# Counting each engine's lead across a whole tile when a batch's value rows are divided between TensorE and VectorE

## The chip, the cores and the metric

The kernel runs on one core of one Trainium2 chip. The metric is the device time of one execution in microseconds (us), as the median of several runs. TensorE is called PE in the profile, VectorE is DVE, ScalarE is ACT, GpSimd is POOL and SyncE is SP.

## What is computed

One decoder layer for 1024 prompt tokens and 32 sample tokens: a front part (projections, windowed attention, memory attention, a chunked MLP, gates and an output projection), and then for every token a retrieval among 16384 experts (PEER). The experts' part is the one that this case is about:

```python
def one(xb):                                   # a tile of 128 tokens
    q = (xb @ wq).reshape(t, PEER_HEADS, 2, PEER_HALF)
    s = jnp.einsum('thpd,pkd->thpk', q, sub)
    sv, si = lax.top_k(s, PEER_TOPK)
    ...                                        # e: 8 heads x 16 experts of each token, g: their weights
    a = jax.nn.gelu(jnp.einsum('td,thkd->thk', xb, pu[e]), approximate=False)
    return jnp.einsum('thk,thkd->td', g * a, pv[e])
```

Each token so reads 128 rows of `pu` and 128 rows of `pv`, of 1024 float32 numbers each.

## The kernel before

**Tiles and batches.** The prompt has 8 tiles of 128 tokens (tile 0 to 7). The 128 chosen experts ("slots") of a tile are taken in 32 batches of NB = 4 slots. The sample tokens are tile 8, packed into 8 batches. So there are 264 batches; batch n belongs to tile n // 32. For each batch POOL issues four gathers of `peer_u` rows into `u_ring` and four of `peer_v` rows into `v_ring`; each ring holds two batches. A gather moves 512 KB.

**A step.** The kernel is a written-out list of steps, one for each batch (`STEPS`), and all engines walk through it in the same order. In step n

- DVE makes the first two dot products of batch n (L1951), then `weigh(n - 1)`: the four coefficients of batch n-1 (L1961), and those value rows of batch n-1 that are DVE's, added straight into `h_buf` (L1965). Then it makes the other two dot products of batch n, and then its part of the step's front units.
- ACT makes diagonal matrices of the coefficients (L1576), one for each row that PE takes, does its part of the units, and the GELU of batch n (L1593). In tiles 0 to 3 that GELU stands behind the step's units, in later tiles ahead of them.
- PE does its part of the step's units first, and then the rest of the value rows of batch n-1: each is a product of the diagonal matrix with the gathered rows, accumulated in PSUM (L1361; the profile counts 4 matmuls for one row).

So each of the four value rows of a batch is done either by DVE (a "DVE row") or by PE (a "PE row"). `ON_VECTOR[n]`, read by `on_vector(n)`, tells how many of batch n are DVE's; batch n-1's rows are worked on in step n, and it is `rows[n]` of the planner that sets them.

**Front units.** The front part of the next group of tiles (groups are tile 0, tiles 1 to 3, tiles 4 to 8) is cut into units: `turn` (transposes, L991 on PE, copied out at L1648 on DVE), `chunk` (L1028), `chunk_norm` (L1662), `block` (L1008), `scores`, `exps`, `divide`, `probs`, `mix` (attention: L1097, L1103, L1113, L1121 on PE; L1693, L1717, L1735 on DVE; L1444, L1467 on ACT), `gate` (L1259, L1264), `out` (L1274), `turn_h` (L1285 on PE, L1825 on DVE), `query` (L1308). Choosing the experts of the next tile is `keys`, `first`, `second`, `best`, `found`, `experts`, nearly all on DVE. A PSUM bank of a unit is free again when DVE or ACT has read it; four banks rotate among the units.

**The planner.** `spread_out` (L309) puts the units of the next group's front part into the steps of the present group. For each step it keeps `load`, the estimated microseconds of PE and of DVE in this step (from a table of costs, with `DOTS` = 5.6 us for the dots on DVE, 1.95 us for a PE row, 1.35 us for a DVE row), starting from `over`, what the step before had beyond `room`. Units are added while the better engine split stays under `room` + 1.5; then `best_split` (L300) tries each number of DVE rows and takes the one with the smaller of the two engines' maxima. If not all units fit, `room` grows by 0.1 and all is done again. The number of DVE rows feeds back through `over` into where units go.

Of the kernel before, what the change touches and what calls it, by code (L numbers as in the profile page):

```python
# [63 lines left out]
NB = 4  # L64
# [65 lines left out]
def batch_in_tile(batch):  # L130
    return batch - BATCHES * tile_of(batch)
# [177 lines left out]
def spread_out(units, first, others):  # L309

    steps = len(others)
    room = 10.0
    while True:
        out, rows, where = [[] for _ in range(steps)], [0] * steps, {}
        over, n, at = [0.0, 0.0], 0, iter(units)
        u = next(at, None)
        for n in range(steps):
            load = [over[0], over[1] + DOTS]  # L320
# [1867 lines left out]
```

How the kernel before makes its waits and increments, by code:

```python
    def settle(self):  # L594
        if self.last:
            self.eng.wait_ge(*self.last)
# [216 lines left out]
            def load_x(x):  # L813
                n, g = feed(x), group_of(x)
                before, _ = x_before(n)
                if before is not None:
                    sp.wait_ge(f_mm, upto("turn", before, 1))
                if g:
                    sp.wait_ge(f_mm, upto("nturn", GROUP_TILES[g - 1][-1], 1))
                    sp.wait_ge(h_squared, GROUP_TILES[g - 1][-1] + 1)
                    for k in range(1, MOST):
                        sp.wait_ge(h_stored[k], h_stores(g - 1, k))
                send(x_buf[0:width(x), XBUF[n], :], t["x"][x * P:x * P + width(x), :], x_in[XBUF[n]])
# [1 line left out]
            def load_mem(m):  # L825
                n = 1 + m
                before, _ = x_before(n)
                if before is not None:
                    sp.wait_ge(f_mm, upto("turn", before, 1))
                send(x_buf[:, XBUF[n], :], t["mem"][m * P:(m + 1) * P, :], x_in[XBUF[n]])
# [1 line left out]
            def values(x):  # L832
                if x == PTILES - 1:
                    sp.wait_ge(*gone("values", x))
                    send(t["v_prompt"], v_nat[:, x % 4, :], stored)
                elif x == PTILES:
                    sp.wait_ge(*gone("values", x))
                    send(t["v_sample_new"], v_nat[0:SAMPLE, x % 4, :], stored)
# [6 lines left out]
            def mem_k(m):  # L845
                sp.wait_ge(*gone("mem_k", m))
                send(t["mk_out"][m * P:(m + 1) * P, :], mk_nat[:, m, :], mem_stored)
```

## Time and profile before

| | us |
|---|---|
| median of 3 runs | 3424.83 (3423.95 to 3428.5) |
| the profiled execution, its time | 3424.06 |
| its span, first to last instruction | 3421.8 |
| PE busy / DVE busy in the span | 2905.8 / 2480.4 |
| ACT busy / POOL busy | 706.0 / 2089.0 |

The profiled execution lies 0.8 us below the median; 2.3 us of its time lie around the span. The page gives the busy time of each engine, its course in 40 slices of 85.5 us, the granted clock of TensorE and the rate of the DMAs. The timelines used further down have one engine's instructions in order of time: start, duration, line, operation, the tiles written and read, and how many instructions are merged in the row. In brackets stands how long the engine was idle before the row and what ended that.

### The profile page before, as it was taken

The numbers are of one execution on the slowest core, as the hardware profiler recorded it, in microseconds if no ns is written. First come the engines' busy times: TensorE is split into PE (matmuls) and PEld (weight loads), VectorE is DVE, ScalarE is ACT, GpSimd is POOL, SyncE is SP. The second block draws the span as 40 slices with busy tenths as digits, with TensorE's granted clock in tenths as the row PEclk, the third lists the DMA queues.
The fourth block names the chain that finished last, engine by engine and source line by source line (L and its number), as shares of the span: only waits on it lengthen the run. The fifth ranks groups of instructions, "written<-read, shape, count | busy, mean of one in ns | idle before, by whom it ended". The sixth has DMA issues, their size and how long they took to land.

```text
span 3421.8 us, 31672 instructions
## 1 busy us (share of the span) xinstructions
PE 2905.8 (85%) x9539; PEld 1652.0 (48%) x9539; DVE 2480.4 (72%) x5839; ACT 706.0 (21%) x1803; POOL 2089.0 (61%) x2130
## 2 busy tenths in 40 slices
PE   8989899999998879999999977777777777878776
PEld 5866555454575446777736733333233323333331
DVE  1266886678878887989889976667666667777764
ACT  2231411023213421111102121112111211221111
POOL 0033553336656666666666677777777777777775
PEclk9999899999899977999999999898989899898987
DMA  7767788999989999999999999999999999999997
GB/s 286 278 259 263 282 327 323 331 342 367 369 293 369 372 409 409 409 410 403 372 403 407 407 409 409 409 409 408 399 409 409 406 395 409 404 402 397 408 404 313
DMA packets 359848, 1273.83 MB, mean 372 GB/s; under 512 B 37532, under 2 KB 41392, under 8 KB 359664
## 3 DMA queue, kind: packets, MB, share of 16 engines
q0 software_dynamic: 304624, 1108.16, 83.0%
q1 hardware_dynamic: 55056, 163.66, 12.9%
q8 instruction: 78, 1.28, 0.2%
q14 instruction: 90, 0.74, 0.1%
HBM read 1260.92 MB, written 11.73 MB: 372 GB/s over the span
## 4 chain that ended last, share of the span: by engine, by line
PE 34%; POOL 21%; DMA 20%; DVE 14%; issue 9%; ACT 2%; DVEq 0%; POOLq 0%; SPq 0%; ACTq 0%
DMA v_ring_sb<-peer_v,i_all_sb 16%; POOL u_ring_sb L2055 11%; POOL v_ring_sb L2067 10%; PE ps L1361 9%; PE ps L1008 5%; PE ps L1259 5%; DVE u_ring_sb L1951 5%; PE ps L1308 4%; DVE h_buf_sb L1965 3%; PE ps L1264 3%; DMA u_ring_sb<-peer_u,i_all_sb 2%; PE ps L1274 2%; DMA v_ring_sb<-peer_v,i_packed_sb 2%; PE ps L1028 1%; ACT area_sb L1444 1%
## 5 line engine op out<-in xcount | busy, mean ns | idle before, releaser
L1361 PE MATMUL ps<-v_ring_sb,diag_sb 128*128 128x512 f32 x2756 | 1398.6, 663 | 367.6 <-DMA v_ring_sb<-peer_v,i_all_sb 347.8
L2055 POOL DMA_INDIRECT u_ring_sb<-peer_u,i_all_sb x1024 | 1012.4, 989 | 811.7 <-DVE u_ring_sb L1951 353.2
L1951 DVE SCALAR_TENSOR_TENSOR u_ring_sb<-u_ring_sb,ps 128x1024 f32<-128x1024 f32 x1056 | 1255.2, 1217 | 314.6 <-DMA u_ring_sb<-peer_u,i_all_sb 278.1
L2067 POOL DMA_INDIRECT v_ring_sb<-peer_v,i_all_sb x1024 | 1008.7, 985 | 466.1 <-issue 274.1
L1361 PEld LDWEIGHTS ps<-v_ring_sb,diag_sb 128*128 128x128 f32 x2756 | 567.4, 212 | 1134.0 <-issue 665.1
L1965 DVE SCALAR_TENSOR_TENSOR h_buf_sb<-v_ring_sb,c_sb,h_buf_sb 128x1024 f32<-128x1024 f32 x335 | 430.7, 1286 | 154.2 <-DMA v_ring_sb<-peer_v,i_all_sb 123.3
L1576 ACT ACTIVATE diag_sb<-ident_sb,c_sb 128x128 f32<-128x128 f32 x689 | 225.2, 391 | 1298.6 <-DVE c_sb L1961 1289.9
L1259 PE MATMUL ps<-xnT_sb,w_ring_sb 128*128 128x256 f32 (+3 forms) x1280 | 330.5, 412 | 4.7 <-DVE h_buf_sb L1985 2.8
L1259 PEld LDWEIGHTS ps<-xnT_sb,w_ring_sb 128*128 128x128 f32 x1280 | 235.6, 192 | 95.5 <-issue 16.2
L1308 PE MATMUL ps<-xnT_sb,w_ring_sb 128*128 128x384 f32 (+3 forms) x896 | 215.7, 403 | 1.1 <-issue 1.1
L1308 PEld LDWEIGHTS ps<-xnT_sb,w_ring_sb 128*128 128x128 f32 x896 | 160.2, 190 | 56.6 <-issue 3.7
L1008 PE MATMUL ps<-xnT_sb,w_ring_sb 128*128 128x256 f32 (+3 forms) x688 | 176.2, 417 | 0.0
L1264 PE MATMUL ps<-feats_sb,w_ring_sb 128*128 128x384 f32 (+3 forms) x640 | 170.4, 409 | 1.8 <-DVE area_sb L1801 1.8
L1593 ACT ACTIVATE gelu_sb<-act_sb 128x4 f32<-128x4 f32 x264 | 53.9, 204 | 494.4 <-DVE u_ring_sb L1951 493.8
L1008 PEld LDWEIGHTS ps<-xnT_sb,w_ring_sb 128*128 128x128 f32 x688 | 128.0, 194 | 48.5 <-issue 6.3
L1264 PEld LDWEIGHTS ps<-feats_sb,w_ring_sb 128*128 128x128 f32 x640 | 117.0, 190 | 43.2 <-DVE area_sb L1801 2.9
L1526 ACT ACTIVATE area_sb<-ps,gate_b_sb 128x256 f32<-128x256 f32 (+2 forms) x96 | 45.8, 478 | 335.2 <-PE ps L1259 316.1
L1961 DVE TENSOR_TENSOR c_sb<-gelu_sb,g_all_sb 128x4 f32<-128x4 f32 x256 | 42.3, 165 | 98.1 <-ACT gelu_sb L1593 65.5
L1274 PE MATMUL ps<-w_ring_sb,area_sb 128*128 128x512 f32 (+1 forms) x256 | 111.4, 593 | 2.2 <-issue 2.2
L1801 DVE SCALAR_TENSOR_TENSOR area_sb<-area_sb,ps 128x256 f32<-128x256 f32 (+2 forms) x64 | 27.5, 429 | 83.2 <-PE ps L1264 78.1
L1951 DVE DVE_READ_ACCUMULATOR u_ring_sb<-u_ring_sb,ps 128x1 f32 x1056 | 87.2, 83 | 0.0
L1274 PEld LDWEIGHTS ps<-w_ring_sb,area_sb 128*128 128x128 f32 (+1 forms) x256 | 45.7, 180 | 66.0 <-issue 65.9
(278 smaller groups left out, 2272.7 us busy)
## 6 DMA issues: line engine op xcount, KB each, us to landing
w_ring_sb<-w_d SPq DMA_DIRECT2D x28, 1536.0 KB, 10.4
w_ring_sb<-w_q SPq DMA_DIRECT2D x10, 2048.0 KB, 14.6
u_ring_sb<-peer_u,i_all_sb POOLq DMA_INDIRECT x1024, 13.1
v_ring_sb<-peer_v,i_all_sb POOLq DMA_INDIRECT x1024, 13.4
w_ring_sb<-w_b SPq DMA_DIRECT2D x7, 2048.0 KB, 14.2
w_ring_sb<-w_out SPq DMA_DIRECT2D x4, 2048.0 KB, 17.5
feats_sb<-x SPq DMA_DIRECT2D x13, 512.0 KB, 14.3
u_ring_sb<-w_d SPq DMA_DIRECT2D x4, 1536.0 KB, 6.6
```

Of the source, the lines that this page charges most:

```text
L1008: last = mm(bank("block", g, n, s)[:, 0:W], w[:, c, :], xnT[:, c, C], start=c == 0, stop=c == DC - 1)
L1259: last = mm(bank("gate", g, i, j, s)[:, 0:W], w[:, c, :], xnT[:, c, C], start=c == 0, stop=c == DC - 1)
L1264: last = mm(bank("proj", g, i, j, s)[:, 0:W], w[:, DC + c, :], feats[:, branch + c, C], start=c == 0, stop=c == BC - 1)
L1274: last = mm(bank("out", x, half)[0:R, :], merged[:, c, W], w[:, c, :], start=c == 0, stop=c == DC - 1)
L1308: last = mm(bank("query", g, n, s)[:, 0:W], w[:, c, n % 4 * P:(n % 4 + 1) * P], xnT[:, c, C], start=c == 0, stop=c == DC - 1)
L1361: last = mm(ps[0:M, half, :], diag[:, n % 2, j, 0:M], v_ring[:, n % 2, j, half * 512:(half + 1) * 512], start=opens, stop=closes)
L1576: A.add(fn(diag[:, (n - 1) % 2, j, 0:M], (ident if M == P else idents)[:, :], ACT.Copy, scale=c4[:, (n - 1) % 2, j:j + 1]), diags, TENSOR_ ...
L1593: A.add(fn(gelu4[:, n % 2, :], act4[:, n % 2, :], ACT.Gelu), gelus, n + 1)
L1951: V.add(v.scalar_tensor_tensor(u, u, 1.0, n2_cur[:, :], ALU.mult, ALU.mult, accum_out=act4[:, n % 2, j:j + 1]), dots, NB * n + j + 1)
L1965: V.add(v.scalar_tensor_tensor(h_buf[:, x % 2, :], v_ring[:, n % 2, j, :], c4[:, n % 2, j:j + 1], h_buf[:, x % 2, :], ALU.mult, ALU.add), ...
L2055: g.indirect_dma_start(u_ring[:, n % 2, j, :], None, t["peer_u"], index(n, j)).then_inc(u_in[n % 2][j], 16)
L2067: g.indirect_dma_start(v_ring[:, n % 2, j, :], None, t["peer_v"], index(n, j)).then_inc(v_in[n % 2][j], 16)
```

## The change

```diff
-        over, n, at = [0.0, 0.0], 0, iter(units)
+        over, ahead, n, at = [0.0, 0.0], [0.0, 0.0], 0, iter(units)
...
-            rows[n] = best_split(*load, first + n - 1)[1]
+            own = [load[k] - over[k] + ahead[k] for k in range(2)]
+            rows[n] = best_split(*own, first + n - 1)[1]
+            ahead = [own[0] + (NB - rows[n]) * TENSOR_ROW, own[1] + rows[n] * VECTOR_ROW]
+            ahead = [a - min(ahead) for a in ahead]
             ends = [load[0] + (NB - rows[n]) * TENSOR_ROW, load[1] + rows[n] * VECTOR_ROW]
             over = [max(0.0, e - room) for e in ends]
```

Where before each step divided its rows by its own load and what the step before had over `room`, it now divides them by its own work and by `ahead`: how much more one engine has been given than the other, summed from the start of the group. Nothing is computed otherwise; the sum of a token's rows only takes another order. No instruction but DVE rows (L1965), PE rows (L1361) and their diagonals (L1576) changes its number. In all 335 DVE rows become 321 and 721 PE rows become 735. By tile:

| tile | batches whose number of DVE rows changes, from and to | DVE rows more or fewer |
|---|---|---|
| 0 | 5: 0 to 4; 6: 0 to 3; 11: 2 to 1; 24: 1 to 4; 29: 1 to 4; 30: 1 to 4 | +15 |
| 1 | 34: 2 to 4; 36: 1 to 0; 38: 3 to 2; 39: 3 to 4; 40: 1 to 0; 41: 1 to 0; 42: 3 to 2; 43 and 44: 3 to 4; 60: 4 to 2 | -2 |
| 2 | nine batches from 74 to 94 by one row each | -1 |
| 3 | 97: 3 to 2; 98: 3 to 4; 99: 2 to 1; 117: 4 to 1; 118 and 119: 1 to 2; 125: 2 to 1 | -3 |
| 4 to 7 | 25 batches by one row each: 24 from 1 to 0, one (198) from 1 to 2 | -23 |

26 units also change their step by one: `chunk` 7 and 8 and three of the `chunk_norm`s go from steps 36 to 38 to steps 35 to 37, four `block`s one step earlier and one later between 37 and 48, and thirteen `query`s and three units of tile 4's first choice of experts one step earlier between 115 and 126. On SP one load of weights (`w_b`) so comes to stand ahead of the store of tile 0's output. POOL's order is the same.

DVE in steps 5 to 6, from the rows of batch 4 to the scores of tile 1. L1965 are DVE rows, L1961 the coefficients, L1951 the dots, L1693 the scores. Before:

```order
L1965 SCALAR_TENSOR_TENSOR h_buf_sb<-v_ring_sb,c_sb,h_buf_sb 128x1024 x4
L1951 SCALAR_TENSOR_TENSOR u_ring_sb,act_sb<-u_ring_sb,ps 128x1024 x4
L1961 TENSOR_TENSOR c_sb<-gelu_sb,g_all_sb 128x4
L1951 SCALAR_TENSOR_TENSOR u_ring_sb,act_sb<-u_ring_sb,ps 128x1024 x2
L1840 MAX sv_sb<-key_scores_sb 128x8 x4
L1843 MAX_INDEX sif_sb<-sv_sb,key_scores_sb 128x8 x4
L1845 MATCH_REPLACE rest_sb<-sv_sb,key_scores_sb 128x128 x4
L1693 SCALAR_TENSOR_TENSOR area_sb<-bias_sb,ps 128x256 x8
```

and now (the line numbers are 3 higher in the changed file):

```order
L1968 SCALAR_TENSOR_TENSOR h_buf_sb<-v_ring_sb,c_sb,h_buf_sb 128x1024 x4
L1954 SCALAR_TENSOR_TENSOR u_ring_sb,act_sb<-u_ring_sb,ps 128x1024 x4
L1964 TENSOR_TENSOR c_sb<-gelu_sb,g_all_sb 128x4
L1968 SCALAR_TENSOR_TENSOR h_buf_sb<-v_ring_sb,c_sb,h_buf_sb 128x1024 x4
L1954 SCALAR_TENSOR_TENSOR u_ring_sb,act_sb<-u_ring_sb,ps 128x1024 x2
L1843 MAX sv_sb<-key_scores_sb 128x8 x4
L1846 MAX_INDEX sif_sb<-sv_sb,key_scores_sb 128x8 x4
L1848 MATCH_REPLACE rest_sb<-sv_sb,key_scores_sb 128x128 x4
L1696 SCALAR_TENSOR_TENSOR area_sb<-bias_sb,ps 128x256 x8
```

Four DVE rows (batch 5) now stand ahead of the scores.

PE in steps 29 to 33, from the last queries of group 1 to the last transposes for group 2. Before, three batches' PE rows (x6 are three rows here) lie between the queries and the transposes, and after the first transposes:

```order
L1308 MATMUL ps<-xnT_sb,w_ring_sb 128x384 x88
L1361 MATMUL ps<-v_ring_sb,diag_sb 128x512 x6
L1295 MATMUL ps<-ws_T_smp_sb,ident_sb 128x128 x8
L1361 MATMUL ps<-v_ring_sb,diag_sb 128x512 x6
L1324 MATMUL ps<-subT_sb,area_sb 128x128 x4
L991 MATMUL ps<-ident_sb,feats_sb 128x128 x24
L1361 MATMUL ps<-v_ring_sb,diag_sb 128x512 x6
L991 MATMUL ps<-ident_sb,feats_sb 128x128 x8
L991 MATMUL ps<-ident_sb,feats_sb 128x32 x8
L1361 MATMUL ps<-v_ring_sb,diag_sb 128x512 x8
```

and now:

```order
L1311 MATMUL ps<-xnT_sb,w_ring_sb 128x384 x88
L1298 MATMUL ps<-ws_T_smp_sb,ident_sb 128x128 x8
L1327 MATMUL ps<-subT_sb,area_sb 128x128 x4
L994 MATMUL ps<-ident_sb,feats_sb 128x128 x24
L1364 MATMUL ps<-v_ring_sb,diag_sb 128x512 x6
L994 MATMUL ps<-ident_sb,feats_sb 128x128 x8
L994 MATMUL ps<-ident_sb,feats_sb 128x32 x8
L1364 MATMUL ps<-v_ring_sb,diag_sb 128x512 x8
```

The PE rows of batches 29 and 30 are gone from PE and stand on DVE.

PE in steps 35 to 38, from `chunk` 6 (and in the first row of the second piece `chunk` 7) to the rows of batch 37. Before:

```order
L1028 MATMUL ps<-w_ring_sb,xnT_sb 128x512 x8
L1361 MATMUL ps<-v_ring_sb,diag_sb 128x512 x4
L1324 MATMUL ps<-subT_sb,area_sb 128x128 x4
L1028 MATMUL ps<-w_ring_sb,xnT_sb 128x512 x8
L1361 MATMUL ps<-v_ring_sb,diag_sb 128x512 x4
L1028 MATMUL ps<-w_ring_sb,xnT_sb 32x512 x8
L1361 MATMUL ps<-v_ring_sb,diag_sb 128x512 x6
L1008 MATMUL ps<-xnT_sb,w_ring_sb 128x256 x8
L1361 MATMUL ps<-v_ring_sb,diag_sb 128x512 x8
```

and now:

```order
L1031 MATMUL ps<-w_ring_sb,xnT_sb 128x512 x16
L1327 MATMUL ps<-subT_sb,area_sb 128x128 x4
L1031 MATMUL ps<-w_ring_sb,xnT_sb 32x512 x8
L1364 MATMUL ps<-v_ring_sb,diag_sb 128x512 x12
L1011 MATMUL ps<-xnT_sb,w_ring_sb 128x256 x8
L1011 MATMUL ps<-xnT_sb,w_ring_sb 128x288 x8
L1364 MATMUL ps<-v_ring_sb,diag_sb 128x512 x8
```

The two rows of batch 34 are gone, `chunk` 7 and 8 stand one step earlier, and the rows of batches 35 and 36 (2 and 4) stand behind each other.

## Rows read from the trace of the kernel before

**Rows 1.** The page: busy time; granted clock and DMA rate in 40 slices

```profile
PE 2905.8 (85%) x9539; PEld 1652.0 (48%) x9539; DVE 2480.4 (72%) x5839; ACT 706.0 (21%) x1803; POOL 2089.0 (61%) x2130
...
PEclk9999899999899977999999999898989899898987
...
GB/s 286 278 259 263 282 327 323 331 342 367 369 293 369 372 409 409 409 410 403 372 403 407 407 409 409 409 409 408 399 409 409 406 395 409 404 402 397 408 404 313
```

**Rows 2.** Stages: stretch, length, busy time of each engine, granted clock, DMA share, GB/s

```profile
336.40:445.40 109.00, 94.79 (x358) 57.66 (x356) 89.24 (x204) 46.23 (x135) 61.81 (x59) 0.89 0.82 293
458.90:680.20 221.30, 219.96 (x656) 123.62 (x655) 144.05 (x236) 17.56 (x37) 88.81 (x91) 1.00 0.89 324
...
1187.00:1982.00 795.00, 742.33 (x2839) 510.11 (x2840) 694.52 (x1464) 137.54 (x332) 532.53 (x526) 0.93 1.02 401
1982.00:3300.00 1318.00, 993.43 (x2154) 422.03 (x2153) 930.72 (x2477) 256.94 (x694) 970.74 (x1010) 0.90 1.02 405
```

**Rows 3.** Timeline of PE, steps 34 to 38: `chunk`, rows, `block`

```profile
854.52 3.60 PE L1361 MATMUL ps<-v_ring_sb,diag_sb 128*128 128x512 f32 x8
...
865.04 5.42 PE L1361 MATMUL ps<-v_ring_sb,diag_sb 128*128 128x512 f32 x12
870.29 3.62 PE L1008 MATMUL ps<-xnT_sb,w_ring_sb 128*128 128x256 f32 x16
...
877.52 9.94 PE L1361 MATMUL ps<-v_ring_sb,diag_sb 128*128 128x512 f32 x16 [3.62 <-ACT diag_sb L1576]
```

**Rows 4.** Timelines of DVE and of PE, steps 25 and 26: `turn_h`, rows, `query`

```profile
686.50 3.68 DVE L1825 TENSOR_TENSOR xnT_sb<-ps,norm_col_sb 128x512 f32<-128x512 f32 x6
...
692.87 5.46 DVE L1965 SCALAR_TENSOR_TENSOR h_buf_sb<-v_ring_sb,c_sb,h_buf_sb 128x1024 f32<-128x1024 f32 x4
```

```profile
695.72 5.65 PE L1308 MATMUL ps<-xnT_sb,w_ring_sb 128*128 128x384 f32 x17
```

**Rows 5.** Timelines of DVE and of PE, steps 6 to 8: attention of tile 1

```profile
343.93 0.16 DVE L1961 TENSOR_TENSOR c_sb<-gelu_sb,g_all_sb 128x4 f32<-128x4 f32 x1 [5.16 <-ACT gelu_sb L1593]
...
349.60 2.74 DVE L1693 SCALAR_TENSOR_TENSOR area_sb<-bias_sb,ps 128x256 f32<-128x256 f32 x8
...
365.90 0.17 DVE L1713 TENSOR_TENSOR row_sb<-row_sb 128x8 f32<-128x8 f32 x1 [4.51 <-ACT row_sb L1445]
```

```profile
350.40 3.48 PE L1103 MATMUL ps<-mkT_sb,feats_sb 128*128 128x256 f32 x8 [4.02 <-DVE area_sb L1693]
353.67 14.14 PE L1361 MATMUL ps<-v_ring_sb,diag_sb 128*128 128x512 f32 x32
368.69 1.97 PE L1113 MATMUL ps<-ident_sb,area_sb 128*128 128x128 f32 x16 [0.87 <-DVE area_sb L1717]
```

**Rows 6.** Timeline of PE, steps 12 to 14: end of the attention, first gates

```profile
445.67 2.02 PE L1139 MATMUL ps<-area_sb,mv_sb 128*128 128x128 f32 x16 [1.16 <-DVE area_sb L1730]
...
458.49 5.40 PE L1259 MATMUL ps<-xnT_sb,w_ring_sb 128*128 128x384 f32 x16 [1.35 <-DVE feats_sb L1735]
```

**Rows 7.** Timelines of DVE and of PE, steps 30 to 32: transposes for group 2

```profile
796.36 1.28 DVE L1965 SCALAR_TENSOR_TENSOR h_buf_sb<-v_ring_sb,c_sb,h_buf_sb 128x1024 f32<-128x1024 f32 x1 [1.15 <-DMA v_ring_sb<-peer_v,i_all_sb]
...
803.03 3.67 DVE L1648 TENSOR_TENSOR xnT_sb<-ps,norm_col_sb 128x512 f32<-128x512 f32 x6
```

```profile
779.17 5.31 PE L1361 MATMUL ps<-v_ring_sb,diag_sb 128*128 128x512 f32 x12
...
803.86 1.94 PE L991 MATMUL ps<-ident_sb,feats_sb 128*128 128x128 f32 x8 [6.34 <-DVE xnT_sb L1648]
```

**Rows 8.** Timelines of PE and of POOL, step 61: attention of tile 6

```profile
1187.50 1.97 PE L1113 MATMUL ps<-ident_sb,area_sb 128*128 128x128 f32 x8 [9.79 <-DVE feats_sb L1735]
```

```profile
1187.11 0.94 POOL L2055 DMA_INDIRECT u_ring_sb<-peer_u,i_all_sb  x1 [4.51 <-DVE u_ring_sb L1951]
```

**Rows 9.** Timeline of PE, step 99: `gate` units of group 2

```profile
1646.27 4.12 PE L1259 MATMUL ps<-xnT_sb,w_ring_sb 128*128 128x288 f32 x16 [2.81 <-DVE h_buf_sb L1985]
```

**Rows 10.** Waits in us from 1982 to 3300: engine, line, releaser, total, times, longest

```profile
PE ps L1361 <- DMA v_ring_sb<-peer_v,i_all_sb: 324.5, 122, 5.3
```

## The prediction

> **What bounds the kernel now.** The page comes first, and in it the DMA rates by slice. From slice 14 (1197 us) on nearly all show 400 to 410 GB/s, before that 259 to 373 [rows 1]. A gather moves 512 KB and a batch has eight, so 4.19 MB at 409 GB/s are 10.25 us for a batch: the later part of the kernel can't be faster than its DMAs, whatever PE and DVE do. The table of stages says the same: DMA share 1.02 from 1187 us on, and there PE and DVE have idle time of their own [rows 2]. So what the change can win or lose, it wins or loses ahead of 1187 us, and a microsecond there goes on to the end in full, since the bytes behind it stay as many.
>
> Ahead of 1187 us PE is the busiest (90% and more), but not alone in every stretch. In the gates (458.9 to 680.2) it works 219.96 of 221.3 us: PE's own queue is the bound there. In the attention (336.4 to 445.4) it works 94.79 of 109 us and DVE 89.24 [rows 2]: the two wait for each other in turn, and ACT stands between. The timelines of the places that change show which of them a row would move, and that I read for each place: whose wait ends last just before the next unit starts.
>
> **The price of a row.** On PE two rows take 3.60 us and three 5.42 [rows 3], so 1.8 us each; on DVE four take 5.46 us [rows 4], so 1.37 each. Where PE's queue is the bound, a row given to DVE wins 1.8 us; where PE waits for DVE, it costs 1.37 us.
>
> **Tile 0, batches 5 and 6 (+4 and +3 DVE rows), steps 6 and 7.** In step 6 DVE waits 5.16 us for the GELU, whose place in ACT's queue is behind PE's units; only then come the coefficients, the rows, two dots, the key work and the scores. PE waits 4.02 us for the first scores to be read [rows 5]. The four rows of batch 5 stand behind DVE's wait and ahead of the scores, so nothing hides them: all of DVE is 5.5 us later. The three rows of batch 6 (4.1 us) fall into the 4.51 us in which DVE waits for the exponentials [rows 5] and are free. PE's next step, the transposes at 368.69, waits for DVE's division, and did so before by only 0.87 us; the 14.14 us of PE rows ahead of it (eight rows, seven of which go) are no longer anyone's bound [rows 5]. The chain GELU, rows, scores, exponentials, division, transposes is the path: **+5.4 us** (5.5, less 0.1 from shorter diagonals and rounding). What follows is the same alternation with unchanged rows, so it shifts as a whole. Bounds: -0.9 if the rows could hide (PE's wait of 0.87 gone), +5.5.
>
> **Batch 11 (-1), step 12.** PE gets 1.8 us more where it waits 1.16, so it is 0.6 late; DVE is 1.4 early, and PE's wait for it of 1.35 [rows 6] shrinks to nothing while PE's own 0.6 stays: about **-0.6 us** (bounds -1.4, +0.6).
>
> **Batch 24 (+3), step 25.** `turn_h` on DVE ends at 690.2 and now 4.1 us later, 694.3. PE's queries start at 695.72 behind three PE rows [rows 4], which go; they wait for DVE until 694.4: **-1.3 us** (bounds -5.4, +4.1). DVE stays 4.1 us late for a while, but behind it come long waits for PE.
>
> **Batches 29 and 30 (+3 each), steps 30 and 31.** DVE has 8.2 us more ahead of the copies of the transposes at 803.03. The only wait on that way is 1.15 us for a gather [rows 7], which goes. PE already waited 6.34 us for those copies [rows 7]; the six rows that it loses were no cover for anything else, and it now waits some 17 us more in all. `chunk` 4 can start only behind all transposes. **+7.1 us** (bounds 0, if the DMAs at this place were the limit anyway, and +8.2).
>
> **Tile 1, batches 34 to 44 (as many rows more as fewer) with the units moved.** PE is the bound here except for its wait of 3.62 us at 877.52 [rows 3]. I walked through both engines' queues with the durations of the trace. Now, after the two rows of batch 35, no unit is left in front of the four rows of batch 36, for which DVE gives the coefficients at 868.3: it does two rows more (2.7 us) and a `chunk_norm` (1.75 us) ahead of them. PE, through with its units at 862.2, waits 6.7 us there and no longer at 877.52. When both orders have made `block` 2-11-0 and the rows of batch 38, the old one stands at 903.9 and the new at 904.6. The rest, batches 39 to 44, adds and takes away three PE rows each. So +0.7. The four rows behind the old wait took 9.94 us where the clock was low and four normally take 7.1; if a wait of twice the length brings the same again, +3.5. I take the middle, **+2.1 us** (bounds -1, +6).
>
> The Trainium skill, on the page "TensorE: Matmul & The Clock Gate" (Part 1), says that the array runs at half rate by default and that only activity releases it; of itself that rule speaks against taking rows from a PE that waits. The 9.94 us row behind a wait agrees with it. By the rule the new waits at 359, 781 and 862 would each cost the same 2.8 us, and the sum would be 8.4 us higher, less what is in it; that is the fourth case below.
>
> **Batch 60 (-2), step 61.** PE waits 9.79 us for DVE's copy, POOL 4.51 us for DVE's dots [rows 8]; both behind the four rows of batch 60, of which two (2.8 us) go. PE has to do them (3.6 us) between its transposes, which leaves it 0.5 us late by 1195. From here the DMAs count: they restart with POOL, up to 2.8 us earlier. **-2 us** (bounds -2.8, +0.5).
>
> **Tiles 2 and 3.** Most batches change by one row and back, where the DMAs run at 409. At step 99 PE waits 2.81 us for DVE [rows 9], which has one row more: **+1.4**. The rows given to PE at batches 117 to 125 (+2 in sum, 3.6 us) stand in a stretch at 1.02 DMA share, and are at most partly seen: **+0.5** (bounds 0, +3.6).
>
> **Tiles 4 to 7 (23 PE rows more).** PE waited 324.5 us for gathers here [rows 10]; 23 rows at 1.8 us are 41 us, in 25 of 132 batches, each with 10.25 us for at most four rows (7.1 us). Nothing at this price; what hides it is PE's wait for the gather, and if that were gone a row would cost 1.8 us. 0 (bounds 0, +3). The load of `w_b` that SP now sends ahead of the store of tile 0: nothing waits for the store before tile 2. 0.
>
> **The sum.** 5.4 - 0.6 - 1.3 + 7.1 + 2.1 - 2.0 + 1.4 + 0.5 = +12.6 us. Against the profiled execution, 3424.06 + 12.6 = 3436.7; the median of the runs is 0.8 higher, so **3437.5 us**. This case's own range is 3430 to 3444.
>
> **The rivals.**
>
> *PE's queue is the bound everywhere ahead of 1187 us.* For it: PE 2905.8 us busy against DVE's 2480.4 [rows 1], and the gates. Then tile 0 wins 15 x 1.8 = 27 us, batch 60 gives back 3.6 and tiles 2 and 3 four rows, 7.2: 3424.8 - 16 = 3409. Against it: at five of the six places in tile 0 PE waits for DVE or ACT just there [rows 5 to 7]. The Trainium skill, "Perfetto Trace Analysis" (Identifying the Most-Contended Engine), warns that matmul busy time isn't a measure of how loaded TensorE is and wants weight-load time beside it, which is 48% here; the trace agrees that PE's 85% hides waits. Chance 0.13.
>
> *The late DVE of steps 30 to 32 is hidden by the DMAs.* They run at 367 to 369 GB/s in that slice and the one behind [rows 1]; if their backlog sets the pace from 784 to 820 us, the 7.1 goes: +5.5, 3430. Against it: only 1.15 us of wait for a gather stand on the way. Chance 0.2, together with other small sums within 0.2%.
>
> *Clock.* The new waits let the granted clock fall at three more places: +12.6 + 6 to 8 = 3445. It decides if PE's rows behind a wait take 9.9 instead of 7.1 us for four. Chance 0.12.
>
> *The late tiles become PE's.* If the 23 rows were seen, up to +41: 3475. It needs PE to be busy when gathers land, which rows 10 denies. Chance 0.02.
>
> *The change doesn't do what it says.* It should even out the engines, but its `ahead` credits DVE with time that the table thinks free and that is a wait in truth (for the GELU in step 6). That is no case apart, it is why I forecast a loss.
>
> **How the numbers follow.** The forecast has 0.53. A measurement of this kernel can tell about 0.2% (6.8 us) from no change, so same is 3418 to 3431.6. Faster: 0.13, and 0.01 from others: 0.14. Same: 0.2. Slower: 0.53 + 0.12 + 0.01 = 0.66. The range leaves out most of the fast case and the last: 3422 to 3447.
>
> **What would show it.** Right: the first scores' read (L1696 after) about 5.5 us later against the coefficients of batch 5, PE's wait there 9 us or more; copies at L1651 7 us later against the start of step 30, with PE idle over 12 us before; queries of group 1 starting 1 us nearer to the end of `out`; DMA share after 1187 us unchanged and steps of 10.2 us in tiles 4 to 7. Wrong: batch 5's rows starting ahead of the GELU's wait, or DVE idle between batch 30's rows and the copies; a start of step 34 earlier than before. If step 34 is 11 us later and the end isn't, the DMA reasoning failed.

## The result

| | before | after |
|---|---|---|
| median, runs on one chip (us) | 3424.39 (3422.84 to 3428.5) | 3442.34 (3441.68 to 3446.01) |
| the profiled execution, its time / its span | 3424.06 / 3421.8 | 3441.68 / 3439.9 |

The changed kernel is slower: ratio 1.0053, 95% interval 1.0035 to 1.007, or +17.9 us. 3437.5 was forecast, with 3422 to 3447 as the range, and slower as the likeliest outcome. Medians and ratios count fast runs alone; three executions of 5982 to 7187 us, beside the run that gives batch 60 two DVE rows, are left out.

### The profile page after: what moved, and what is told of

Read it like the earlier page. It is cut to its first block, busy times and chain, and to the rows that moved or that the text cites. A ratio compares the mean times of both kernels' runs of the same rounds, so it can differ in the third digit from the quotient of the medians.

```text
span 3439.9 us, 31756 instructions
## 1 busy us (share of the span) xinstructions
PE 2918.1 (85%) x9595; PEld 1662.5 (48%) x9595; DVE 2461.5 (72%) x5825; ACT 709.2 (21%) x1817; POOL 2071.7 (60%) x2130
## 3 DMA queue, kind: packets, MB, share of 16 engines
q1 hardware_dynamic: 55056, 163.66, 12.8%
## 4 chain that ended last, share of the span: by engine, by line
PE 40%; DMA 20%; POOL 18%; DVE 12%; issue 8%; ACT 2%; DVEq 0%; SPq 0%; POOLq 0%; ACTq 0%
DMA v_ring_sb<-peer_v,i_all_sb 15%; PE ps L1364 11%; POOL u_ring_sb L2058 9%; POOL v_ring_sb L2070 8%; PE ps L1262 7%; PE ps L1311 6%; PE ps L1011 6%; DVE u_ring_sb L1954 4%; PE ps L1267 3%; DVE h_buf_sb L1968 3%; DMA u_ring_sb<-peer_u,i_all_sb 2%; PE ps L1277 2%; DMA v_ring_sb<-peer_v,i_packed_sb 2%; PE ps L1031 1%; ACT area_sb L1447 1%
## 5 line engine op out<-in xcount | busy, mean ns | idle before, releaser
L1954 DVE SCALAR_TENSOR_TENSOR u_ring_sb<-u_ring_sb,ps 128x1024 f32<-128x1024 f32 x1056 | 1255.4, 1217 | 398.9 <-DMA u_ring_sb<-peer_u,i_all_sb 355.4
L2058 POOL DMA_INDIRECT u_ring_sb<-peer_u,i_all_sb x1024 | 1000.4, 977 | 848.5 <-DVE u_ring_sb L1954 388.7
L1364 PEld LDWEIGHTS ps<-v_ring_sb,diag_sb 128*128 128x128 f32 x2812 | 577.0, 211 | 1124.4 <-issue 695.7
L1968 DVE SCALAR_TENSOR_TENSOR h_buf_sb<-v_ring_sb,c_sb,h_buf_sb 128x1024 f32<-128x1024 f32 x321 | 412.6, 1285 | 95.2 <-DMA v_ring_sb<-peer_v,i_all_sb 62.1
L1954 DVE DVE_READ_ACCUMULATOR u_ring_sb<-u_ring_sb,ps 128x1 f32 x1056 | 87.3, 83 | 0.0
```

The costliest lines, as they stand in the source:

```text
L1364: last = mm(ps[0:M, half, :], diag[:, n % 2, j, 0:M], v_ring[:, n % 2, j, half * 512:(half + 1) * 512], start=opens, stop=closes)
L1954: V.add(v.scalar_tensor_tensor(u, u, 1.0, n2_cur[:, :], ALU.mult, ALU.mult, accum_out=act4[:, n % 2, j:j + 1]), dots, NB * n + j + 1)
L1968: V.add(v.scalar_tensor_tensor(h_buf[:, x % 2, :], v_ring[:, n % 2, j, :], c4[:, n % 2, j:j + 1], h_buf[:, x % 2, :], ALU.mult, ALU.add), ...
L2058: g.indirect_dma_start(u_ring[:, n % 2, j, :], None, t["peer_u"], index(n, j)).then_inc(u_in[n % 2][j], 16)
```

## The profile after

The page, beside [rows 1]:

```profile
PE 2918.1 (85%) x9595; PEld 1662.5 (48%) x9595; DVE 2461.5 (72%) x5825; ACT 709.2 (21%) x1817; POOL 2071.7 (60%) x2130
...
PEclk9999799998999987999999988899989898989987
...
GB/s 303 274 263 261 272 315 325 328 336 336 368 293 359 383 396 410 409 410 405 377 403 407 384 387 409 409 409 409 409 409 409 408 403 405 408 390 409 406 396 320
```

DVE has 19 us less work, as 14 rows at 1.37 us say, and PE 12 us more, where 14 rows at 1.8 us would be 25; neither tells where 18 us went. Slices 22 and 23 (1892 to 2064 us) do: 384 and 387 GB/s, where before stood 407 to 409. The stages, beside [rows 2], each taken over the same steps (stretch, length, busy time of PE, PEld, DVE, ACT, POOL, granted clock, DMA share, GB/s):

```profile
333.40:444.90 111.50, 82.00 (x321) 52.26 (x320) 96.66 (x210) 44.34 (x129) 63.03 (x59) 0.80 0.81 288
459.80:682.40 222.60, 221.26 (x660) 124.37 (x659) 144.11 (x237) 18.80 (x38) 87.54 (x90) 1.00 0.88 321
1195.50:2000.00 804.50, 747.85 (x2862) 514.12 (x2863) 689.06 (x1459) 138.60 (x336) 530.78 (x523) 0.93 1.01 396
2000.00:3318.00 1318.00, 1023.70 (x2234) 436.75 (x2233) 904.38 (x2458) 263.18 (x714) 959.17 (x1013) 0.90 1.02 406
```

In the attention PE does 12.8 us less and DVE 7.4 us more than before, and the stage is 2.5 us longer: PE only waits longer there. The last stage is as it was (405 GB/s before, 406 now).

To see where the time goes, I take the start of a step as the start of its first dot (L1951 before, L1954 after) in DVE's timeline, and subtract before from after. The kernel does nothing different ahead of step 5, and is 2.8 us early at step 1 by chance; the runs further down are between 3.3 us earlier and 1.7 us later than before at step 5. Behind that, the difference grows by:

| steps | what changed there | forecast | measured |
|---|---|---|---|
| 1 to 11 | batches 5, 6 | +5.4 | +3.7 |
| 11 to 15 | batch 11 | -0.6 | +1.2 |
| 15 to 30 | batch 24 | -1.3 | +1.4 |
| 30 to 34 | batches 29, 30 | +7.1 | +7.3 |
| 34 to 60 | rows and units of 34 to 48 | +2.1 | +0.4 |
| 60 to 65 | batch 60 | -2.0 | +2.1 |
| 65 to 113 | tile 2, start of tile 3 | +1.4 | -1.4 |
| 113 to 129 | batches 117 to 125, queries moved | +0.5 | +6.8 |
| 129 to the end | tiles 4 to 7 | 0 | -0.4 |
| sum (of unrounded rows) | | +12.6 | +20.9 |

20.9 less the 2.8 of chance is 18.1, the difference of the two spans within 0.1. So the medians say +17.9 and a profile counted from step 1 says 20.9; a single trace is not better than 3 us in its total.

How far its parts can be trusted shows in four traces with the same steps and rows up to batch 116, batch 60 of one of them left aside: the changed kernel and the runs below that put back batch 60, put back batches 117 to 125, and move the GELU. Counted from step 5, the first row is +3.93 to +3.95 in each, and the rows from step 11 to 60 agree within about 0.4 us. The row from 60 to 65 is +2.1, +2.3 and +2.4 in the three with two DVE rows at batch 60. Behind that it is worse: from 65 to 113 the four give -1.4, 0.0, +2.0 and -1.1, so that row shows nothing of 1 or 2 us, and from 113 to 129 the two that are alike there give +6.8 and +5.5.

## Where the time went, read in the trace

**Step 6.** DVE and PE after, beside [rows 5]:

```profile
340.93 0.16 DVE L1964 TENSOR_TENSOR c_sb<-gelu_sb,g_all_sb 128x4 f32<-128x4 f32 x1 [5.16 <-ACT gelu_sb L1596]
341.20 5.46 DVE L1968 SCALAR_TENSOR_TENSOR h_buf_sb<-v_ring_sb,c_sb,h_buf_sb 128x1024 f32<-128x1024 f32 x4
...
352.17 2.74 DVE L1696 SCALAR_TENSOR_TENSOR area_sb<-bias_sb,ps 128x256 f32<-128x256 f32 x8
...
361.79 4.07 DVE L1968 SCALAR_TENSOR_TENSOR h_buf_sb<-v_ring_sb,c_sb,h_buf_sb 128x1024 f32<-128x1024 f32 x3
```

```profile
352.98 3.78 PE L1106 MATMUL ps<-mkT_sb,feats_sb 128*128 128x256 f32 x8 [9.59 <-DVE area_sb L1696]
```

The wait for the GELU is the same 5.16 us, the four rows stand behind it, and the scores are read 11.24 us behind the coefficients instead of 5.67: 5.6 us later. PE waits 9.59 us instead of 4.02. That is the step as forecast, to 0.1 us.

**Step 26.** PE behind `turn_h`, beside [rows 4]:

```profile
693.66 1.94 PE L1288 MATMUL ps<-ident_sb,feats_sb 128*128 128x128 f32 x8 [10.23 <-DVE xnT_sb L1828]
696.60 28.96 PE L1311 MATMUL ps<-xnT_sb,w_ring_sb 128*128 128x384 f32 x80 [1.01 <-issue]
```

Against the start of step 15 the queries begin 1.2 us nearer than before (696.6 less 695.7, less the 2.1 us by which step 15 is late), the -1.3 of the forecast. But the same 80 matmuls take 28.96 us, where they took 25.96. The granted clock of that stretch is the reason (after, then before):

```profile
696.60:725.50 28.90, 28.90 (x81) 16.79 (x82) 18.40 (x36) 2.06 (x5) 13.44 (x13) 0.90 0.90 324
```

```profile
695.70:721.70 26.00, 26.00 (x83) 15.38 (x82) 13.50 (x30) 2.06 (x5) 12.08 (x12) 1.00 0.91 329
```

PE is busy all the time in both, at 1.00 of the clock (2.4 GHz) before and 0.90 after; in its first 5.4 us after, from 696.60 to 702.00, the clock was 0.50 (1.2 GHz). But there was a wait before the change too, of 6.05 us, and a low clock behind it. It fell on other work, the three rows of batch 24 that stood between the transposes and the queries:

```profile
687.33 1.94 PE L1285 MATMUL ps<-ident_sb,feats_sb 128*128 128x128 f32 x8 [6.05 <-DVE xnT_sb L1825]
689.07 6.82 PE L1361 MATMUL ps<-v_ring_sb,diag_sb 128*128 128x512 f32 x12
```

These rows took 6.82 us, where three take 5.42 [rows 3], at 0.77 of the clock. Now they are gone from PE, PE waits 10.23 us, and the queries stand in their place behind the wait.

**Steps 30 to 32.** PE behind the first transposes, beside [rows 7]:

```profile
786.12 0.60 PE L994 MATMUL ps<-ident_sb,feats_sb 128*128 128x128 f32 x4
804.12 1.97 PE L994 MATMUL ps<-ident_sb,feats_sb 128*128 128x128 f32 x8 [17.40 <-DVE ps L1946]
```

Here PE stands idle for 17.4 us until DVE is through with its rows, and step 34 is 7.3 us later than step 30 was.

**Steps 61 to 64.** POOL, PE and DVE, beside [rows 8]:

```profile
1195.50 0.93 POOL L2058 DMA_INDIRECT u_ring_sb<-peer_u,i_all_sb  x1 [1.74 <-DVE u_ring_sb L1954]
1196.74 0.93 POOL L2058 DMA_INDIRECT u_ring_sb<-peer_u,i_all_sb  x1 [0.30 <-issue]
1202.25 0.94 POOL L2070 DMA_INDIRECT v_ring_sb<-peer_v,i_all_sb  x1 [4.58 <-PE ps L1364]
```

```profile
1195.89 1.97 PE L1116 MATMUL ps<-ident_sb,area_sb 128*128 128x128 f32 x8 [7.01 <-DVE feats_sb L1738]
1197.65 1.91 PE L1124 MATMUL ps<-ident_sb,area_sb 128*128 128x128 f32 x8
1199.36 4.34 PE L1364 MATMUL ps<-v_ring_sb,diag_sb 128*128 128x512 f32 x8
```

```profile
1225.85 1.28 DVE L1968 SCALAR_TENSOR_TENSOR h_buf_sb<-v_ring_sb,c_sb,h_buf_sb 128x1024 f32<-128x1024 f32 x1 [5.04 <-DMA v_ring_sb<-peer_v,i_all_sb]
```

POOL's first wait for DVE shrinks from 4.51 to 1.74 us: the 2.8 us that were forecast. But the two rows that PE now has stand behind its probabilities, at 1199.36, and the slots of `v_ring` are free only when they are done. POOL waits 4.58 us for that, and its gathers of values, which before went out right behind those of `peer_u`, are late. In step 64 DVE waits 5.04 us for the values of batch 63, whose gathers stand behind these in POOL's queue.

**Steps 122 to 127.** DVE's coefficients in steps 123 to 125 and PE's first rows at the end of the queries:

```profile
1953.00 0.17 DVE L1964 TENSOR_TENSOR c_sb<-gelu_sb,g_all_sb 128x4 f32<-128x4 f32 x1 [4.36 <-ACT gelu_sb L1596]
1963.76 0.21 DVE L1964 TENSOR_TENSOR c_sb<-gelu_sb,g_all_sb 128x4 f32<-128x4 f32 x1 [0.46 <-ACT gelu_sb L1596]
1978.43 0.16 DVE L1964 TENSOR_TENSOR c_sb<-gelu_sb,g_all_sb 128x4 f32<-128x4 f32 x1 [4.32 <-ACT gelu_sb L1596]
```

```profile
1989.61 5.65 PE L1364 MATMUL ps<-v_ring_sb,diag_sb 128*128 128x512 f32 x9 [7.85 <-ACT diag_sb L1579]
```

The four steps from 123 on (123 to 126), before and after (columns as in the stages):

```profile
1932.90:1972.20 39.30, 37.87 (x157) 29.10 (x156) 37.02 (x53) 5.37 (x16) 29.41 (x30) 1.00 1.03 409
```

```profile
1946.30:1992.70 46.40, 38.55 (x159) 30.55 (x158) 35.70 (x52) 5.44 (x17) 28.84 (x29) 0.93 0.88 331
```

The same four steps take 46.4 us instead of 39.3. Before, DVE does not wait for the GELU there, and the DMAs run at 409 GB/s. Now steps 115, 122 and 124 hold four units of `query` where they held three, and ACT copies them all ahead of the GELU. DVE waits for it and frees `u_ring` late, POOL waits 4.52 us for that at 1961.29 and again at 1986.72, where before its longest wait for DVE in these steps was 1.74, and the DMAs fall to 331 GB/s (352 in the first three steps). The kernel is 10.3 us later against before at step 126 than it was at step 113; 3.5 of them come back by step 129, and the 6.8 that are left stay to the end.

## The experiments

Unless said otherwise an edit overrides `ON_VECTOR` behind L421 and leaves the list of steps as it was. Step times are differences from the trace of before.

**Batch 5 alone.**

```diff
 STEPS, ON_VECTOR = build_steps()
+ON_VECTOR[5] = VECTOR_SETS[4]
```

> The kernel before with one difference: the four value rows of batch 5 are DVE's instead of PE's. Theory (DVE is late behind the GELU, its rows stand ahead of the scores): step 6 is 5.4 us longer, everything behind it up to 1187 us shifts as a whole, and the kernel is 5.4 us slower than before, 3429.8 us (ratio 1.0016). Rival (PE's queue is the bound here): 4 x 1.8 = 7.2 us faster, 3417.2. Second rival (the delay is given back by the DMAs' slack before 1187 us): step 6 longer, end within 1 us of before.

3425.38 us, ratio 1.0007 (0.9998 to 1.0016). Step 6 is 5.6 us longer and PE waits the same 9.59 us as in the changed kernel:

```profile
355.82 3.78 PE L1105 MATMUL ps<-mkT_sb,feats_sb 128*128 128x256 f32 x8 [9.59 <-DVE area_sb L1695]
```

1.2 us come back in step 10, 1.3 more by step 50, and the span is 4.1 us longer. The mechanism is as forecast, and the rival of PE's queue falls. The second rival, an end within 1 us of before, is not excluded by the medians, whose interval reaches 1; against it speak the one trace's starts of steps, 4.2 us late at step 25 and still 2.9 at step 50. What follows does not shift as a whole.

**Batches 29 and 30 alone.**

```diff
+ON_VECTOR[29] = ON_VECTOR[30] = VECTOR_SETS[4]
```

> The kernel before with one difference: batches 29 and 30 have four DVE rows instead of one. Theory: the copies of the transposes start 7.1 to 8.2 us later after the start of step 30, PE idles over 12 us ahead of its second transposes, step 34 starts 7.3 us later, and the end is 7.1 us later, 3431.5 us (ratio 1.0021). Rival (the DMAs set the pace here and hide a late DVE): step 34 at most 2 us later, the end the same. Rival (PE's queue is the bound): 10.8 us faster.

3430.29 us, ratio 1.0022 (1.0012 to 1.0031). Step 34 starts 7.1 us later against step 30, and PE waits as in the changed kernel:

```profile
800.49 1.97 PE L993 MATMUL ps<-ident_sb,feats_sb 128*128 128x128 f32 x8 [17.39 <-DVE ps L1945]
```

The largest single term of the sum is shown: the DMAs do not hide it, and PE's queue is not the bound.

**Batches 6, 11 and 24 alone.**

```diff
+for n, r in {6: 3, 11: 1, 24: 4}.items():
+    ON_VECTOR[n] = VECTOR_SETS[r]
```

> The kernel before with the changes of three batches of tile 0 only: 6 (0 to 3 DVE rows), 11 (2 to 1), 24 (1 to 4). By the prediction 0 - 0.6 - 1.3 = -1.9 us, 3422.9 for a kernel before of 3424.8 (ratio 0.9994). By the trace of the changed kernel, where PE's queries of step 26 took 29.0 us instead of 26.0 at a granted clock of 0.86 instead of 1.00 behind a wait of 10.2 us: batch 6 -0.4, batch 11 +1.2, batch 24 +1.8, together +2.6 us (ratio 1.0008) at the start of step 34, with the queries again at a low clock. Rival (PE's queue is the bound): 5 rows fewer on PE, 9 us faster.

3420.72 us, ratio 0.9995 (0.9985 to 1.0005): no difference. In the steps, batch 6 gives -0.4, batch 11 costs +0.9 and batch 24 +0.1, its queries at 0.94 of the clock:

```profile
695.01 27.68 PE L1310 MATMUL ps<-xnT_sb,w_ring_sb 128*128 128x384 f32 x80 [1.01 <-issue]
```

```profile
695.00:722.70 27.70, 27.69 (x82) 16.25 (x83) 18.48 (x37) 2.06 (x5) 13.44 (x14) 0.94 0.89 325
```

In six traces the 80 queries stand behind the same wait of 10.23 us: they take 27.68 us in this one and 28.94 to 29.10 in the other five (granted clock 0.89 or 0.90), and 25.96 before. So the queries pay 1.7 to 3.1 us there, and what they pay in one run doesn't say exactly what they pay in the next. The expectation from the trace was off by this term (+1.8, measured +0.1), the prediction by this one and by batch 11 (-0.6, measured +0.9).

**Batch 60, from both sides.** First the changed kernel with its four DVE rows back, then the kernel before with two.

```diff
+ON_VECTOR[60] = VECTOR_SETS[4]    # the changed kernel
```

> The changed kernel with one difference: batch 60 has four DVE rows, as before the change, instead of two. By the prediction (the two rows are worth 2 us of DVE's time) this is 2 us slower than the changed kernel, 3444.3 us (1.0058 of before). The rival, formed from the trace of the changed kernel: PE makes these two rows late, 4.3 us behind its probabilities; POOL, which waits 4.6 us for them at 1202 us, issues the gathers of values late, and step 64 pays 4.7 us. Then step 62 starts 2.7 us later than in the changed kernel, step 65 about 2 us earlier, and the end is 2 us earlier, 3440.4 us (1.0047).

```diff
+ON_VECTOR[60] = VECTOR_SETS[2]    # the kernel before
```

> The kernel before with one difference: batch 60 has two DVE rows instead of four. The prediction's term: -2.0 us. By the trace of the changed kernel and of the one with batch 60 put back: step 61 is 2.7 us shorter and step 64 4.7 us longer, because PE makes the two rows late and POOL's gathers wait for them; end +1 to +2 us, ratio 1.0003 to 1.0006. If steps 64 and 65 are as before, the term of -2 was right and the 4.7 us of the changed kernel have another cause.

With four rows in the changed kernel: 3442.41 us, 1.0058 (1.0044 to 1.0072), POOL waits 4.52 us for DVE as before, its gathers of values follow at once, DVE's wait in step 64 is 0.74 us, and step 65 starts 1.4 us earlier than in the changed kernel. With two rows in the kernel before, step 61 is 2.6 us shorter, and then:

```profile
1189.93 0.93 POOL L2069 DMA_INDIRECT v_ring_sb<-peer_v,i_all_sb  x1 [4.94 <-PE ps L1363]
```

```profile
1212.77 1.28 DVE L1967 SCALAR_TENSOR_TENSOR h_buf_sb<-v_ring_sb,c_sb,h_buf_sb 128x1024 f32<-128x1024 f32 x1 [4.72 <-DMA v_ring_sb<-peer_v,i_all_sb]
```

Step 64 is 4.3 us longer. By step 65 the two rows cost 1.4 us in the one pair of traces and 1.7 in the other, where a gain of 2 was forecast. What becomes of it behind that differs: the two traces with the changed steps stand within 0.1 us of each other again at step 73 and at step 113, so the 1.4 us of the first pair are made up, while in the second pair nothing comes back and the end is 3.6 us later against step 60. So the sign of the term up to step 65 is shown from both sides, its worth at the end is not. The medians (0.9994, 0.9984 to 1.0005, for the second) can't show so little; they speak against a large effect either way.

**Rows or moved units.** The kernel with the changed steps and the old rows, and the one with the old steps and the changed rows. The first overrides the 57 batches whose rows differ with the numbers of before, the second the same batches with the new ones.

> The changed kernel's steps (26 units one step earlier or later) with the rows of the kernel before. Theory: the units moved are the cause of the loss of steps 113 to 129 and rows make it smaller, so these steps lose 7 to 10 us here, with DVE waiting 4 us for the GELU in the steps of four queries, and the DMA rate under 350 GB/s in steps 123 to 127; tile 1's moves alone cost between -1 and +3; end 7 to 12 us later than before, 3432 to 3437 (ratio 1.002 to 1.0035). Rival (only rows matter, moves are free): within 1 us of before.

> The steps of the kernel before with all rows of the changed one: no unit moved. Theory (steps 113 to 129 lose by the moved units): these steps lose 0 to 3.6 us here instead of 6.8, tile 0 as in the changed kernel (+13.6 us from the start of step 1 to that of step 34), and the end is 3 to 5 us earlier than the changed kernel's, 3437 to 3439 (ratio 1.0037 to 1.0044). Rival (rows alone matter): the time of the changed kernel, 1.0053.

Moves alone: 3433.5 us, 1.0033 (1.0021 to 1.0046). Rows alone: 3436.2 us, 1.0037 (1.0024 to 1.005). In steps:

| steps | changed kernel | moves alone | rows alone |
|---|---|---|---|
| 34 to 60 | +0.4 | +1.1 | -2.2 |
| 60 to 113 | +0.7 | +3.3 | +3.3 |
| 113 to 129 | +6.8 | +7.9 | +0.5 |

Rows alone cost +0.5 us in steps 113 to 129, the term of the sum, though the traces can't tell it to better than about 1 us; the 13 queries and three units of the first choice that moved cost 7.9 by themselves, with DVE's waits of the changed kernel and a DMA rate, in the first three steps from 123 on, of 329 GB/s where the changed kernel has 352:

```profile
1937.40:1977.50 40.10, 35.47 (x155) 29.00 (x153) 29.66 (x42) 4.25 (x13) 24.15 (x24) 0.99 0.88 329
```

The two don't seem to add: 11.4 and 14.1 us of medians are 25.5, and the change has 17.9, but the intervals of the three ratios are too wide to show that, and the largest difference in the steps lies between 60 and 113, where the traces repeat badly. Of the 3.3 us that each has between steps 60 and 113 I can name 2.6 for rows alone (steps 60 to 65, batch 60); the rest stays open.

**Old rows at batches 117 to 125 in the changed kernel.**

```diff
+for n, r in {117: 4, 118: 1, 119: 1, 125: 2}.items():    # the changed kernel
+    ON_VECTOR[n] = VECTOR_SETS[r]
```

> The changed kernel with one difference: batches 117, 118, 119 and 125 have 4, 1, 1 and 2 DVE rows, as before the change; the units stay where the changed kernel has them. Steps 113 to 129 lose 7 us in the changed kernel. If the two rows more on PE there are the cause, the steps lose at most 1.5 us and the end is 5 us earlier, 3437.3 us (1.0038 of before). If the queries and first choices that stand one step earlier are the cause, the steps lose the same 7 us (within 1) and the time is that of the changed kernel, 3442.3 (1.0053).

3449.63 us, 1.0069 (1.0053 to 1.0085): worse than the changed kernel, and both expectations missed. With four DVE rows in step 118, which now holds two parts of the first choice of tile 4, DVE is late for the coefficients' diagonals, PE waits and runs slower behind it:

```profile
1913.88 7.09 PE L1366 MATMUL ps<-v_ring_sb,diag_sb 128*128 128x512 f32 x12 [3.31 <-ACT diag_sb L1581]
```

Three rows take 7.09 us there instead of 5.42 [rows 3]. Step 118 alone is 4.5 us longer than before, and just as much in the run with moves alone, which has the same rows there; in the changed kernel it is 0.3 longer. Steps 113 to 129 lose 9.7 us instead of 6.8. (It was 4.7 us later than the changed kernel at step 2 already, by chance, and 7.9 at step 113, so its total says less than its steps.) So the rows that the change took from DVE there repair a part of what the moved units break.

**The GELU's place.** ACT alone is changed:

```diff
+                queries = [u for u in units if u[0] == "query"]
+                early = n is not None and 118 <= n <= 125 and len(queries) > 1
                 for u in units:
+                    if early and u == queries[1]:
+                        expert(n)
                     if u[0] in DO:
                         DO[u[0]](*u[1:])
-                if n is not None and not ahead:
+                if n is not None and not ahead and not early:
                     expert(n)
```

> The changed kernel with one difference on ACT: in steps 118 to 125 the GELU of the batch stands ahead of the step's second query copy instead of behind the last one. No unit and no row moves, PE's and DVE's orders are the changed kernel's. Theory (a query moved one step earlier is one more copy ahead of the GELU, DVE waits for it, and the gathers that DVE frees start late): DVE's waits of 2.5, 2.4, 4.4 and 4.3 us for the GELU fall under 1 us, the DMA rate in steps 123 to 126 is over 390 GB/s, and steps 113 to 129 lose at most 2 us instead of 6.8: end 5 us earlier than the changed kernel's, ratio 1.004. Rival (PE has more to do in these steps, and the GELU's wait only shows PE's pace): DVE no longer waits for the GELU but PE's rows stay late, and the steps lose the same 6.8 us within 1; ratio 1.0053. It could also be worse, if ACT, waiting for DVE's dots, holds the copies of the queries and so PE's banks.

3438.36 us, 1.0044 (1.0027 to 1.0061). Steps 113 to 129 lose 0.3 us instead of 6.8. Steps 123 to 126:

```profile
1947.10:1987.40 40.30, 38.90 (x164) 30.82 (x163) 35.67 (x50) 5.86 (x18) 30.10 (x31) 1.00 1.02 406
```

```profile
1960.04 0.16 DVE L1968 TENSOR_TENSOR c_sb<-gelu_sb,g_all_sb 128x4 f32<-128x4 f32 x1
1970.51 0.16 DVE L1968 TENSOR_TENSOR c_sb<-gelu_sb,g_all_sb 128x4 f32<-128x4 f32 x1
```

The waits ahead of these coefficients are gone, PE has the same queries at the same places, and the DMAs are back at 406 GB/s. So it was not PE's amount of work but the GELU's place in ACT's queue, behind one more copy. This rests on the steps and the waits: the medians of this kernel and of the changed one, 1.0044 and 1.0053, can't be told apart by their intervals. (DVE still waits 2.5 us for the GELU in step 118, against the expectation, and 2.8 in step 126. Both are GELUs that the edit does not move, those of batches 117 and 125; neither wait costs anything that shows in the steps.)

**The opposite direction.** If rows on DVE cost time where PE waits for DVE, taking rows away there should win.

```diff
+for n, r in {9: 0, 10: 0, 24: 0, 29: 0, 30: 0, 31: 0}.items():    # the kernel before
+    ON_VECTOR[n] = VECTOR_SETS[r]
```

> The opposite of the change at places where PE waits for DVE: the kernel before with no DVE row at batches 9, 10, 24, 29, 30, 31 (one each before), six rows more on PE. Theory: ahead of the copies of the transposes at 803 us DVE has three rows less, 3 x 1.37 = 4.1 us earlier, while PE has 7.8 us of waits (1.49 and 6.34) for the 5.4 us of its three rows: step 34 starts 3 to 4 us earlier relative to step 29; batch 24 gives -1.3 (PE's wait of 6.05 for the transposes' copies); batches 9 and 10 -1 to +1. End 3 to 6 us earlier, ratio 0.9982 to 0.9991. Rival (PE's queue is the bound, the idea behind the change): 6 x 1.8 = 10.8 us slower, 1.0032.

3416.3 us, ratio 0.9983 (0.9973 to 0.9992): faster than before. Batches 9 and 10 give -2.5 us in step 10, more than the 1 us allowed for; batch 24 gives 1.4 us in step 25 and has lost them by step 28; batches 29 to 31 give -3.1 between steps 30 and 34. PE behind the transposes:

```profile
784.99 7.13 PE L1363 MATMUL ps<-v_ring_sb,diag_sb 128*128 128x512 f32 x16
791.96 1.05 PE L1326 MATMUL ps<-subT_sb,area_sb 128*128 128x128 f32 x8
792.85 1.91 PE L993 MATMUL ps<-ident_sb,feats_sb 128*128 128x128 f32 x16
797.61 1.16 PE L993 MATMUL ps<-ident_sb,feats_sb 128*128 128x128 f32 x8 [2.84 <-DVE xnT_sb L1650]
```

Its wait is 2.84 us, where it was 6.34 [rows 7] and 17.40 in the changed kernel: rows of PE fill it. Another 2.8 us come in step 41, where nothing was changed; I have no reason for them.

**And further.**

```diff
+for n in (50, 51, 52, 53, 56):    # beside the six above
+    ON_VECTOR[n] = VECTOR_SETS[0]
```

> Further in the direction opposite to the change: no DVE row at batches 9, 10, 24, 29, 30, 31 (one each before, as in the run ahead) and none at batches 50 (2 before), 51, 52, 53 (1 each) and 56 (2 before), in the attention of group 2. If DVE's own time sets the pace there too, each row gives up to 1.37 us: steps 51 to 58 are 3 to 8 us shorter, ratio 0.996 to 0.9975. If the DMAs, which show 389 to 410 GB/s in most of steps 49 to 60, set the pace there, these steps are as long as in the run ahead, and the ratio is 0.9983. If PE's queue is the bound, 7 x 1.8 = 12.6 us slower than the run ahead.

3415.27 us, 0.9974 (0.9964 to 0.9984). This and the run ahead can't be told apart by their intervals. Seven more rows of DVE gone, 68.05 us of its work in this stretch become 60.82 (first the run ahead, then this one):

```profile
1056.00:1131.00 75.00, 64.09 (x264) 37.81 (x263) 68.05 (x160) 30.30 (x92) 50.30 (x51) 0.98 0.94 359
```

```profile
1056.00:1131.00 75.00, 71.39 (x285) 40.67 (x284) 60.82 (x153) 31.63 (x97) 49.14 (x48) 0.99 0.93 340
```

and steps 50 to 58 are 1.2 us shorter: neither the 3 to 8 us of a DVE bound nor the 12.6 of a PE bound. Its median is the lowest of this study.

## Why the prediction was right, and where its steps failed

- **What bounds the kernel**: right in the main. The 7.1 us of batches 29 and 30 are still there at the end (8.9 against step 30), but of the 5.6 of batch 5 alone 4.0 are left, so a microsecond does not go on in full everywhere. (In the row of DMA rates the highest value ahead of slice 14 is 372, not 373.) Tiles 4 to 7 cost nothing (-0.4 us) with 23 rows more on PE; PE's wait for gathers there is 294.1 us instead of 324.5 [rows 10].
- **Batches 5 and 6**: mechanism right, size 3.7 instead of 5.4 (3.95 counted from step 5). "What follows is the same alternation with unchanged rows, so it shifts as a whole" failed: step 10 gave 1.2 back, in the run with batch 5 alone too, and batch 6 another 0.4.
- **Batch 11**: +1.2 (alone +0.9) instead of -0.6. The wait of 1.35 for DVE did shrink; the row more on PE was paid in full and more (three rows took 6.15 us at a granted clock of 0.86, where two took 3.60), and a wait for ACT ahead of it grew from 2.32 to 3.07 us. Bound +0.6 was too narrow.
- **Batch 24**: the start of the queries was right to 0.1 us (-1.2), the term was not: the clock took 3.0 us. I had this price in the sum only for tile 1, and took the three rows that go for plain work; they were the ones that bore the low clock behind the old wait (6.82 us instead of 5.42), and without them the queries bear it. The page "TensorE: Matmul & The Clock Gate" of the Trainium skill (Part 1) says of a kernel's start that the same kernel runs a different number of matmuls at the low clock from run to run. For a wait in the middle of a kernel the six traces here show the like: 1.7 to 3.1 us behind the same wait.
- **Batches 29 and 30**: right, +7.3 (alone +7.1 by step 34).
- **Tile 1**: +0.4 instead of +2.1. No run isolates its rows; the runs with rows alone and with moves alone have -2.2 and +1.1 there. PE waited 7.42 us ahead of the four rows, where the walk through the queues had 6.7, but they took 8.67 us, less than the 9.94 of before [rows 3]; the clock's price did not double with the wait:

```profile
880.25 8.67 PE L1364 MATMUL ps<-v_ring_sb,diag_sb 128*128 128x512 f32 x16 [7.42 <-ACT diag_sb L1579]
```

- **Batch 60**: sign wrong. I followed DVE's and PE's order and gave POOL only its first wait. The step that failed is "they restart with POOL, up to 2.8 us earlier": POOL's next gathers wait for PE's rows, and PE's rows stand behind its units. By step 65 this is +2.1; that it lasts to the end is not shown.
- **Tiles 2 and 3**: step 99 is 1.4 us longer, as forecast, but step 100 is 1.4 shorter, and of the row from 65 to 113 (+1.4 forecast, -1.4 measured) the traces can't tell so little. The +0.5 for the rows of batches 117 to 125 fits; what failed is that I costed the thirteen queries moved by a step at nothing, in a sentence on rows alone. The bounds 0 to +3.6 held nothing for them, and they cost 6.8.

So the direction rests on the terms that were shown, 3.7 and 7.3 of the 20.9 us. The nearness of the total does not, and is luck: moved queries, batch 60 and batches 11 and 24 are 14.8 us above their terms, while batches 5 and 6, tile 1, tile 2 and the last tiles are 6.6 below, and chance took 2.8.

The rivals: PE's queue as the bound everywhere is refuted by the runs on batch 5, on 29 and 30 and by the opposite direction (5.8 us faster with six rows more on PE, where it says 10.8 slower). The DMAs do not hide the late DVE. The clock is a real term, but not where this rival had it. Of its three waits, the one of step 6 is followed by a granted clock of 0.50 (353.0 to 370.0), and 16 transposes behind it take 3.68 us instead of 1.97, yet step 7 starts only the 5.6 us later that DVE's order gives; behind the one that ends at 804.12 three rows take 6.18 us, less than the 6.58 of before; the third is that of tile 1. The price was paid at batch 24, which the rival left out. The change did what it says. Its estimate sums costs and holds no wait, so DVE's wait for ACT counts there as free time; that this is its fault is my reading, for no run changes the estimate.

## What to carry over

A row of work belongs to the engine that the other one is not waiting for at that point in the program, not to the one with less work in total; a running balance of busy time can't see this, since waits in it look like room. When a change moves whole units between steps, walk through every in-order queue that holds a part of them: here the third engine's queue, with a short GELU behind one more copy, cost nearly as much as the largest row term (6.8 and 7.3 us). And a buffer's release by a slow engine is a wait of the engine that issues the gathers, so it has to be in the walk too.

## What was not expected of the hardware

- The first third of the traces repeats almost exactly. The changed kernel and the one with batch 60 put back differ by at most 0.3 us in the start of each step from 1 to 61 (up to 1187 us); what varies is the stretch ahead of step 0, by 5 us between runs, and the first five steps, by up to 1.7 us. One profile so resolves an edit of 1 us there, where the intervals of the ratios reach 3 to 6 us to each side. Behind 1187 us it does not: the same code differed by up to 3.4 us between steps 65 and 113.
- Behind an idle stretch of 10.23 us on PE, matmuls of 26 us took 1.7 to 3.1 us longer, at a granted clock of 0.89 to 0.94. Behind one of 6.05 us three rows took 1.4 us longer, at 0.77.
- Waits of 2.4 to 4.4 us on DVE, in a stretch where the DMAs had run at 409 GB/s, left the kernel 6.8 us later to the end, and without them it was 0.3 us later there. From step 129 to the end, where a step takes 10.24 us (the 10.25 of eight gathers at 409 GB/s), no kernel of this study ended more than 1.1 us away from the difference from before that it had at step 129.
